# Expert stage: gating and sparse sums in PSUM, all low halves on GpSimd, slots split three ahead

**Trace summary.** The page is one execution under the profiler, slowest core; times in us unless marked ns, Lnnn a source line. Parts: engine busy times, 40 slices in busy tenths (PEclk is TensorE's granted clock), DMA queues, the critical chain, the costliest instruction groups (busy, mean ns, idle before and its releaser), DMA issues.

```text
span 4911.7 us, 66130 instructions
## 1 busy us (share of the span) xinstructions
PE 4389.7 (89%) x24326; PEld 2291.1 (47%) x24326; DVE 2406.8 (49%) x4548; ACT 2512.6 (51%) x3525; POOL 1767.7 (36%) x910
## 2 busy tenths in 40 slices
PE   3889999989999988997989999998897888887888
PEld 2454444544444434443444444455454554454554
DVE  4554220434334334424421022354599996796894
ACT  2457544547544445744567444364465544445444
POOL 1134433024433334443034333210342127629437
PEclk9889989999999999998899998897999999999999
DMA  3246322017322223622022322200234467768766
GB/s 145 90 152 253 105 80 82 1 50 263 128 85 85 70 70 135 252 95 69 22 73 98 100 90 82 82 31 1 75 120 133 135 185 257 252 194 281 228 199 233
DMA packets 160502, 623.60 MB, mean 127 GB/s; under 512 B 17824, under 2 KB 17952, under 8 KB 156816
## 3 DMA queue, kind: packets, MB, share of 16 engines
q1 hardware_dynamic: 123120, 483.65, 28.6%
q0 software_dynamic: 37152, 136.80, 8.8%
HBM read 618.29 MB, written 2.10 MB: 126 GB/s over the span
## 4 chain that ended last, share of the span: by engine, by line
PE 52%; DVE 19%; issue 14%; POOL 10%; ACT 3%; DMA 1%; SPq 0%; POOLq 0%; DVEq 0%; ACTq 0%
PE ps L720 13%; PE ps L722 13%; PE ps L721 13%; POOL halves L550 6%; POOL rows L606 3%; DVE halves L2550 2%; DVE rows L2512 2%; PE ps L771 2%; DVE rows L2571 1%; DVE rows L2520 1%; DVE lasting L2531 1%; DVE rows L2376 1%; PE ps L916 1%; DVE rows L2541 1%; PE ps L906 1%
## 5 line engine op out<-in xcount | busy, mean ns | idle before, releaser
L550 POOL TENSOR_TENSOR halves<-ring,halves 128x1024 f16<-128x1024 f32 x592 | 1330.2, 2248 | 2473.5 <-ACT halves L1355 2471.3
L720 PE MATMUL ps<-h,halves 128*128 128x512 f16 (+1 forms) x2912 | 1062.7, 365 | 110.5 <-POOL halves L550 72.0
L721 PE MATMUL ps<-h,halves 128*128 128x512 f16 (+1 forms) x2912 | 1061.5, 365 | 0.0
L722 PE MATMUL ps<-h,halves 128*128 128x512 f16 (+1 forms) x2912 | 1060.5, 364 | 0.0
L720 PE MATMUL ps<-rows,halves 128*128 128x512 f16 (+2 forms) x2544 | 914.8, 360 | 91.4 <-DVE rows L1948 44.0
L1352 ACT ACTIVATE ring<-ring 128x1024 f32<-128x1024 f32 x718 | 752.9, 1049 | 439.8 <-DMA ring<-wstream 436.0
L721 PE MATMUL ps<-rows,halves 128*128 128x512 f16 (+2 forms) x2544 | 913.6, 359 | 0.0
L722 PE MATMUL ps<-rows,halves 128*128 128x512 f16 (+2 forms) x2544 | 913.1, 359 | 0.0
L1355 ACT ACTIVATE halves<-ring 128x1024 f16<-128x1024 f32 x718 | 758.8, 1057 | 22.8
L720 PEld LDWEIGHTS ps<-h,halves 128*128 128x128 f16 x2912 | 287.2, 99 | 437.6 <-POOL halves L550 89.6
L722 PEld LDWEIGHTS ps<-h,halves 128*128 128x128 f16 x2912 | 287.6, 99 | 297.0 <-issue 13.5
(11 more groups left out here) (269 smaller groups left out, 5284.5 us busy)
## 6 DMA issues: line engine op xcount, KB each, us to landing
ring<-wstream SPq DMA_DIRECT2D x718, 512.0 KB
rows<-ada SPq DMA_DIRECT2D x96, 768.0 KB, 4.8
rows<-ada_first SPq DMA_DIRECT2D x24, 1024.0 KB, 5.9
x<-x_in POOLq DMA_DIRECT2D x1, 2048.0 KB, 14.0
rows<-u_rows,h POOLq DMA_INDIRECT x128
rows<-v_rows,h POOLq DMA_INDIRECT x128
out<-x SPq DMA_DIRECT2D x8, 256.0 KB, 3.9
rows<-phase_nsa SPq DMA_DIRECT2D x1, 1600.0 KB, 6.9
```

Source lines behind the costliest of these rows:

```text
L550: nc.gpsimd.tensor_tensor(halves[:, j % RING, 1, :], ring[:, j % RING, :], halves[:, j % RING, 0, :], ALU.subtract).then_inc(s_wlow, 1)
L720: nc.tensor.matmul(out_, high, act16[:, 0, :], start=first, stop=False)
L721: nc.tensor.matmul(out_, high, act16[:, 1, :], start=False, stop=False)
L722: return nc.tensor.matmul(out_, low, act16[:, 0, :], start=False, stop=last)
```

**Starting point.**

| | before |
|---|---|
| median of 3 runs | 4909.03 us |
| the profiled execution's own time | 4913.52 us |
| its span in the trace | 4911.7 us |
| PE busy | 4389.7 us, 89% |
| DVE busy | 2406.8 us, 49% |
| ACT busy | 2512.6 us, 51% |
| POOL busy | 1767.7 us, 36% |
| mean granted clock of TensorE | 0.943 |

**Task.**

```python
def peer(hn, w_q, subkeys, u, v):          # u, v: 16384 x 1024
    q = (xt @ w_q).reshape(T, H, 2, PEER_QDIM // 2)
    s = jnp.einsum('thcd,cnd->thcn', q, subkeys).astype(jnp.float32)
    s1, i1 = lax.top_k(s[:, :, 0], K)      # H = 8 heads, K = 16
    s2, i2 = lax.top_k(s[:, :, 1], K)
    cand = (s1[..., :, None] + s2[..., None, :]).reshape(T, H, K * K)
    sc, ci = lax.top_k(cand, K)
    ...
    idx = e1 * PEER_NKEYS + e2
    g = jax.nn.softmax(sc, axis=-1)
    ...
        a = jnp.einsum('cd,chkd->chk', xc, u[ic])
        act = (jax.nn.gelu(a.astype(jnp.float32)) * gc).astype(xc.dtype)
        return jnp.einsum('chk,chkd->cd', act, v[ic])
```

**Patch.** The gated product is kept in PSUM, in place of the gates (banks 6 and 7), instead of SBUF; the sparse input, and later the sparse sums, lie in PSUM banks 2 and 3, so that the up tiles after the first ones use two banks instead of four; ScalarE copies them there and back. GpSimd makes every low half of the stage; in a gated stretch each waits for the one-hot matrices of a given block. ScalarE splits a slot three ahead of its use instead of two, waiting for the slot's earlier user itself, and the DMA into a ring place waits for the low half made from it instead of its last matmul. The gather steps are dealt out anew. Within a gated stretch VectorE goes by blocks, and TensorE does both spreads of a block together.

```diff
-STEPS = (10, 28, 56, 34, 60, 28, 40)
-LAST_STEPS = 24
+STEPS = (24, 28, 48, 28, 50, 30, 48)
+LAST_STEPS = 27
+SPLIT_AHEAD = 3
...
-        gated = [lasting[:, i * T:(i + 1) * T].rearrange("p (e t) -> p e t", t=BLOCK) for i in range(2)]
+        gated = [ps[:, 6 + i, :].rearrange("p (t e) -> p e t", t=BLOCK) for i in range(2)]
+        sparse_ps = ps[:, 2:4, :].rearrange("p b t -> p (b t)")
...
# DMA queue
-                stream(at, end)
+                stream(at, end, s_wlow if kind == "peer" else s_used)
...
# GpSimd
             for stretch, count in enumerate(STEPS):
                 slots = E2_PART - U1_FIRST if stretch == 0 else E2_PART
-                own = stretch in (2, 4, 6)
-                if own:
-                    pool.wait_ge(s_wlow, first + AHEAD)
+                part = (0, 1, None, 2, None, 3, None)[stretch]
                 for s in range(slots):
-                    if own and first + s + AHEAD < n_slots:
-                        weights_low(first + s + AHEAD)
+                    if part is not None:
+                        block_ = min((2 * s * BLOCKS + slots) // (2 * slots) + 2, BLOCKS)
+                        pool.wait_ge(s_hot, 2 * (BLOCKS * part + block_))
+                    if first + s + SPLIT_AHEAD < n_slots:
+                        weights_low(first + s + SPLIT_AHEAD)
...
# TensorE
-                        pe.wait_ge(s_gated16, i * HALF + (b0 + j + 1))
+                        pe.wait_ge(s_actl, i * HALF + (b0 + j + 1))
...
                             for b in due(C * j + k, C * slots, count):
-                                spread(i, b, part)
+                                spread(i, 2 * b, part)
+                                spread(i, 2 * b + 1, part)
...
-                            pe.wait_ge(s_step, 2 * SPARSE)
+                            pe.wait_ge(s_turned, 2)
...
# ScalarE
+                def split_high(n, loops=0, slots=0):
+                    act.wait_ge(s_used, loops * slots + (seen["used"] + n - RING + 1))
+                    weights_high(n, loops, slots)
...
+                act.wait_ge(s_evac, seen["tile"])
+                act.wait_ge(s_picks, FOLD)
+                nc.scalar.activation(sparse_ps, sparse_in, ACT.Copy).then_inc(s_turned, 1)
                 for j in range(E2_PART - U1_FIRST):
-                    weights_high(j + AHEAD)
+                    split_high(j + SPLIT_AHEAD)
...
+                act.wait_ge(s_step, 2 * SPARSE)
+                nc.scalar.activation(sparse_in, sparse_ps, ACT.Copy).then_inc(s_turned, 1)
...
# VectorE
-                    dve.wait_ge(s_actl, b0 + j + 1)
                     nc.vector.scalar_tensor_tensor(
-                        out=gated[j % 2], in0=ps[:, 6 + j % 2, :].rearrange("p (t e) -> p e t", t=BLOCK),
-                        scalar=1.0 / G_SCALE, in1=acts[:, lo:lo + E2_PART, j * BLOCK:(j + 1) * BLOCK],
+                        out=gated[j % 2], in0=gated[j % 2], scalar=1.0 / G_SCALE, in1=acts[:, lo:lo + E2_PART, j * BLOCK:(j + 1) * BLOCK],
...
-                def weights_low(n):
-                    ...
-                        ins = nc.vector.tensor_tensor_reduce(out=row, in0=row, in1=sparse_in, scale=1.0, scalar=0.0,
+                        ins = nc.vector.tensor_tensor_reduce(out=row, in0=row, in1=sparse_ps, scale=1.0, scalar=0.0,
...
-                            ins = nc.vector.scalar_tensor_tensor(out=sparse_in, in0=row, scalar=column(sums_s, k),
-                                                                 in1=sparse_in, op0=ALU.mult, op1=ALU.add)
+                            ins = nc.vector.scalar_tensor_tensor(out=sparse_ps, in0=row, scalar=column(sums_s, k),
+                                                                 in1=sparse_ps, op0=ALU.mult, op1=ALU.add)
...
                 def with_gates(first, slots, part, steps, down=None):
-                    doubled(0, part)
+                    for j in range(2):
+                        doubled(j, part)
                     one_hots(0, part)
                     one_hots(1, part)
-                    for s in range(slots):
-                        weights_low(first + s + AHEAD)
-                        ...
+                    added = 0
+                    for j in range(BLOCKS):
+                        gate(j, part)
+                        if j + 1 < BLOCKS:
+                            one_hots(2 * j + 2, part)
+                            one_hots(2 * j + 3, part)
+                        if j + 2 < BLOCKS:
+                            doubled(j + 2, part)
+                        low(j, part)
+                        for _ in due(j, BLOCKS, steps):
+                            sparse_step()
+                        while down is not None and added < C and j * slots >= 4 * (added + 1) * BLOCKS:
+                            add_down(added, down, first)
+                            added += 1
```

More of the change, by code:

```diff
@@ L287, in build @@
         s_step = sem("expert_rows_used")
+        s_turned = sem("sparse_input_moved")
         s_act = sem("sparse_activations")
@@ L458, in _, with one, stream @@
         def _(sp):
-            def one(n):
+            def one(n, freed):
                 if n >= RING:
-                    sp.wait_ge(s_used, n - RING + 1)
+                    sp.wait_ge(freed, n - RING + 1)
                 sp.dma_start(ring[:, n % RING, :], wstream[n]).then_inc(s_slot[n % RING], 16)
-            def stream(lo, hi):
+            def stream(lo, hi, freed=s_used):
                 whole = (hi - lo) // RING if lo >= RING else 0
@@ L469, in stream @@
                         for j in range(RING):
-                            sp.wait_ge(s_used, i * RING + (lo + j - RING + 1))
+                            sp.wait_ge(freed, i * RING + (lo + j - RING + 1))
                             sp.dma_start(ring[:, (lo + j) % RING, :], wstream[i * RING + (lo + j)])\
@@ L474, in stream @@
                 for n in range(lo, hi):
-                    one(n)
+                    one(n, freed)
             def stream_with_ada(lo, base):
@@ L590, in _ @@
             first = n_slots - slots_of(stages[-1]) + 8 + E2_PART + U1_FIRST
-            lows(done, first + AHEAD)
+            lows(done, first + SPLIT_AHEAD)
             step = 0
@@ L1210, in experts, with up @@
                             mm.then_inc(s_tile, 1)
-                def up(i, j, t0, n0, after=lambda k: None):
-                    pe.wait_ge(s_evac, i * 16 + (t0 + j - LIN_BANKS + 1))
+                def up(i, j, t0, n0, after=lambda k: None, banks=2):
+                    pe.wait_ge(s_evac, i * 16 + (t0 + j - banks + 1))
                     pe.wait_ge(s_wlow, i * 16 + (n0 + j + 1))
                     for k in range(C):
-                        mm = split_tile(ps[:, (t0 + j) % LIN_BANKS, 0:DENSE], (n0 + j) % RING,
+                        mm = split_tile(ps[:, (t0 + j) % banks, 0:DENSE], (n0 + j) % RING,
                                         slice(k * P, k * P + P), h16[:, k, :, SPARSE:T], k == 0, k == C - 1)
@@ L1258, in after, with up_part @@
                             for b in due(C * j + k, C * slots, count):
-                                spread(i, b, part)
+                                spread(i, 2 * b, part)
+                                spread(i, 2 * b + 1, part)
                     return after
-                def up_part():
+                def up_part(banks=2):
                     t0, n0 = seen["tile"], seen["slot"]
@@ L1265, in up_part @@
                         for j in range(16):
-                            up(i, j, t0, n0)
+                            up(i, j, t0, n0, banks=banks)
                     seen["tile"] += E2_PART
@@ L1275, in down_part @@
                         for j in range(16):
-                            down(i, j, part, n0, spread_after(i, j, gates_of, 16, 2 * HALF))
+                            down(i, j, part, n0, spread_after(i, j, gates_of, 16, HALF))
                     seen["slot"] += E2_PART
@@ L1293, in last_part @@
                     seen["slot"] += E2_PART
-                up_part()
+                up_part(LIN_BANKS)
                 for j in range(U1_FIRST):
-                    up(0, j, seen["tile"], seen["slot"])
+                    up(0, j, seen["tile"], seen["slot"], banks=LIN_BANKS)
                 seen["tile"] += U1_FIRST
@@ L1310, in experts @@
                 for j in range(rest):
-                    up(0, j, seen["tile"], seen["slot"], spread_after(0, j, 0, rest, 2 * BLOCKS))
+                    up(0, j, seen["tile"], seen["slot"], spread_after(0, j, 0, rest, BLOCKS))
                 seen["tile"] += rest
@@ L1751, in experts, with gelu @@
                                 .then_inc(s_picks, 1)
-                def gelu(i, j, row0, t0, u0):
+                def split_high(n, loops=0, slots=0):
+                    act.wait_ge(s_used, loops * slots + (seen["used"] + n - RING + 1))
+                    weights_high(n, loops, slots)
+                def gelu(i, j, row0, t0, u0, banks=2):
```

(61 more changed lines are left out.)

**Forecast.** GpSimd was taken to pace plain stretches and VectorE gated ones, where TensorE would then limit. Gains of 60 (gated) + 32 (plain) - 5 (last) made about 87 us, less 8 about 79: 4830 us, range 4795 to 4880.

**Effect.** Faster: a run takes 2.8% less time than it did.

The changed kernel takes 4770.17 us (median of 4 runs, 4766.01 to 4771.59) against 4909.86 us for the kernel before, measured with it: a ratio of 0.9717, 95% interval 0.9705 to 0.9729, about 140 us less. The forecast was 4830 us, with 4795 at the fast end of its range.

The account below looks back on a forecast made before the run.

Parts of the forecast that it names:

- none added for PSUM operands: Closing allowance of the forecast's sum: 8 us taken off for lows slowed by VectorE, nothing added for operands in PSUM.
- the price of a GpSimd operation in plain stretches: Part 2's plain stretch: 92 GpSimd operations at 1.8 us; ten fewer give back 18 us, eight fewer in the other 14.
- The forecast's terms for them: Gather steps dealt out anew: 18 and 14 us gained in the plain stretches, about 5 us lost in the last.
- The gated stretches: VectorE sets their pace, then TensorE at 151 us, 158 allowed: 20 us less in three full ones, little in the first.
- The length of 178 us: Gating of part 2, from the spread matmuls: about 4240 to 4418 us.
- the 39 us of low halves: Gated part 2: VectorE loses 32 low halves at 1.22 us each, falling from about 176 to 137 us.
- The last stretch: Last stretch: eight more gather steps and folding three slots later cost about 5 us, tail included.
- The forecast's way to a loss: GpSimd and VectorE hinder each other: 126 moved lows each holding VectorE up 2.25 us would give 5010 us; slower 0.08.
- the hint: VectorE's gather step takes 1.22 us in a gated stretch with no low on GpSimd, 1.40 us on average.

**Why the prediction was wrong.**

The direction was right, the size was not: 140 us were gained, 79 forecast. The main cause of the measured time is that the sparse sums moved to PSUM. The kernel before with that part alone took 4840.34 us in place of 4910.89, 71 us less; the changed kernel without it took 4951.11 us in place of 4770.17. The forecast gave this part nothing and said no reason: "none added for PSUM operands".

The step that failed was the price of a GpSimd operation in plain stretches. The forecast took 1.8 us for each and kept it, so that ten and eight steps fewer gave 18 and 14 us. But that price was in part the cost of contention, which the change itself removes. A gather issue takes 0.95 us when it meets no VectorE instruction; in the two plain stretches (those without gating) of the kernel before it averaged 1.46 and 1.36 us, since it waited for VectorE's step on the rows gathered earlier, which had two SBUF operands. With the sums in PSUM it fell to 0.95 us there. A low half (a low, for short) and 1.5 gathers then take an estimated 3.6 us (2.14 + 1.5 x 0.95) and fit beside the 24 matmuls of a slot, 3.9 us at 0.162 us each (617 in 100 us). The two plain stretches shrank by 37 and 45 us, to 132 and 131 us, with TensorE busy 100 us of 100. The sums in PSUM alone, steps unchanged, shortened them by 28 and 29 us, the last stretch by 14, and each gated piece by 1 us at most.

The new shares matter too: with the old deal of 56 and 60 steps the changed kernel took 4798.35 us, 28 us more. The forecast's terms for them sum to 27 us (18 + 14 - 5), but that agreement is luck: in the plain stretches they were worth 23 us and not 32, and 9 us came from a gated stretch.

The gated stretches: the forecast took each full one from 178 to 158 us, 60 us for three, and the gain was 47 us over all four. Part 2 went from 171 to 155 us and part 3 from 167 to 161. The length of 178 us was read from windows of 20 us and was 7 too long for part 2, with the plain stretch behind it 9 too short, and part 3 was shorter still. The mechanism held in part: with less load VectorE's busy share fell from 98.63% to 82.53% and TensorE's rose from 85.81% to 91.61%. But the 39 us of low halves taken off VectorE in each full stretch were not worth 20. With these lows back on VectorE the changed kernel took 4809.26 us, 39 us more: of these 22 lie in parts 0 and 1, and only 6 each in parts 2 and 3, although VectorE was full again (98.98%). With the lows on GpSimd, TensorE stood 13.5 us in part 2 for lows that came later.

The last stretch: 5 us more were forecast, and it became 18 us shorter, in spite of eight more steps and a fold three slots later; the sums in PSUM alone gave 14 of that.

The forecast's way to a loss, that the engines hinder each other, is real, and this change avoids it by two of its parts. Without the wait that puts GpSimd's lows behind one-hot matrices the kernel took 4919.95 us. On such hindering the Trainium skill states, in "SBUF — State Buffer", section "Who interferes with whom", that a VectorE instruction with two SBUF inputs contends with a GpSimd instruction that reads SBUF, that the ports they share are an exclusive lock, and that issue order decides who blocks. The traces agree on the lock: a 1.22 us step begun beside a low took 2.64 us and ended 1.08 us after the low, a low begun 0.03 us behind a VectorE operation took 2.65 us in place of 2.14. On the order, recorded starts do not always agree: a step begun 0.40 us ahead of a low, during the gather before it, was held until after that low. The forecast had the hint, a step at 1.22 us in one stretch and 1.40 on average, and used it only for the loss, not for what PSUM would free.

The parts do not add up. Putting back the sums costs 181 us, removing the order of lows 150, yet the whole change brought 140: each is a guard against what moving the lows to GpSimd would do without it. The gated product's place is a smaller one: back in SBUF it cost 21 us. The lead of three slots, the earlier reload of the ring and the order by blocks were not measured alone, so their shares stay open.

**What to carry to other kernels.**

When VectorE and GpSimd run beside each other, compare the mean duration of each operation with its shortest: a gap can be time that one waits inside the other, and it counts as busy time, so that GpSimd's idle column does not show it. Moving one of the two operands of VectorE's steps to PSUM freed both engines here: gather issues fell from 1.44 to 0.98 us on average, steps from 1404 to 1214 and from 1631 to 1286 ns. Where that is not possible, let one engine's piece start behind the other's by a wait; here that wait was worth 150 us. Before a rate such as "1.8 us an operation" is carried over into a forecast, ask which part of it the change itself removes.

**What the runs showed of the hardware.**

Not only GpSimd's arithmetic but also its issue of a gather is held up by VectorE: 0.95 us alone, up to 1.99 us beside a step with two SBUF operands, and 0.95 again beside a step with one of them in PSUM.

The reverse does not hold. With the sums back in SBUF, 18 steps that the timeline lists singly began during a gather with another gather next, and all took their usual 1.21 to 1.29 us. But where a low followed the gather within 0.03 us, all 17 steps that began 0.06 to 0.62 us before that low took 3.3 to 3.84 us: they waited for the whole of a low that began after them. The six that began 0.73 us or more before the low took their usual time, and the low was lengthened instead, to between 2.28 and 2.54 us from 2.14. Why the low goes first in that last stretch of a gather is not shown.

The plain stretches now run the DMA engines at 0.95 and 338 GB/s, where a plain stretch of the kernel before had 0.84 and 280. With the old deal of steps, 26% of the chain that ended last in plain stretch 4 was transfers of gathered rows, so DMA is a second limit beside TensorE there.
